# Suffix sums of stick-breaking attention: float32 products replaced by fp32r products of a high and a low part

## The edit

Once, before the loop, VectorE copies the triangle and the tile of ones to fp32r. In each turn ScalarE copies the masked softplus to fp32r (`softplus_high`) behind its copy of the attention output, and VectorE subtracts that from the softplus (`softplus_low`) behind the log attention. TensorE takes the sum of each head from four fp32r products in place of two float32 products, and waits for the low part in place of the softplus.

```diff
+    SPH = sb("softplus_high", [P, 2, 384], 141, F32R)
+    SPLO = sb("softplus_low", [P, 2, 384], 144, F32R)
+    FROM_R = sb("from_r", [P, P], 147, F32R)
+    ONES_R = sb("ones_r", [P, P], 147.5, F32R)
...
         # ScalarE, end of attention_half(k)
+            if k < 8:
+                act.wait_ge(sp_done, k + 1)
+                if k >= 1:
+                    act.wait_ge(sum_ps, k)
+                else:
+                    act.wait_ge(masks_r, 2)
+                act.activation(SPH[:], by_head(SPL, k), ACT.Copy).then_inc(sp_high, 1)
...
         # VectorE, end of attention_half(k)
+            if k < 8:
+                dve.wait_ge(sp_high, k + 1)
+                dve.tensor_tensor(SPLO[:], by_head(SPL, k), SPH[:].bitcast(F32), ALU.subtract).then_inc(sp_low, 1)
...
         # VectorE, once
         dve.wait_ge(y_done, 2)
+        dve.tensor_copy(FROM_R[:], FROM[:]).then_inc(masks_r, 1)
+        dve.tensor_copy(ONES_R[:], ONES[:]).then_inc(masks_r, 1)
         step(35)
...
         # TensorE
         def suffix_sums(k):
-            pe.wait_ge(sp_done, k + 1)
+            pe.wait_ge(sp_low, k + 1)
...
             for h in range(2):
-                pe.matmul(C_PS[:, h, 0:384], FROM[:], by_head(SPL, k)[:, h, :], start=True, stop=False)
-                last = pe.matmul(C_PS[:, h, P:SEQ], ONES[:], by_head(SPL, k)[:, h, SEQ:384], start=False, stop=True)
+                c = C_PS[:, h, 0:384]
+                pe.matmul(c, FROM_R[:], SPH[:, h, :], start=True, stop=False)
+                pe.matmul(c, FROM_R[:], SPLO[:, h, :], start=False, stop=False)
+                pe.matmul(c[:, P:SEQ], ONES_R[:], SPH[:, h, SEQ:384], start=False, stop=False)
+                last = pe.matmul(c[:, P:SEQ], ONES_R[:], SPLO[:, h, SEQ:384], start=False, stop=True)
             last.then_inc(sum_ps, 1)
```

More of the change, by code:

```diff
@@ L305, in build @@
     final_ok = sem("final_ok")
+    masks_r, sp_high, sp_low = sem("masks_r_ok"), sem("softplus_high_done"), sem("softplus_low_done")
     yz_ok, z_silu, y_done = sem("yz_ok"), sem("z_silu"), sem("y_done")
```

## The computation

```python
def stick_breaking_attention(q, k, v):
    """q,k,v: (B, H, S, Dh). A[t,s] = beta_ts * prod_{s<j<t}(1-beta_tj), s<t."""
    ...
    for i in range(s_ // SB_BLOCK):          # two blocks of 128 tokens
        ...
        z = jnp.einsum('bhtd,bhsd->bhts', qb, kb) * scale
        causal = s_idx[None, :] < t_idx[:, None]
        log_1mb = jnp.where(causal, jax.nn.log_sigmoid(-z), 0.0)
        suffix = lax.cumsum(log_1mb, axis=3, reverse=True) - log_1mb
        log_a = jnp.where(causal, jax.nn.log_sigmoid(z) + suffix, -jnp.inf)
        a = jnp.exp(log_a)
        outs.append(jnp.einsum('bhts,bhsd->bhtd', a, vb.astype(jnp.float32)))
```

## The kernel as it stood

| | |
|---|---|
| time, median of 3 | 1871.83 us |
| profiled execution, time | 1871.02 us |
| profiled execution, span of the trace | 1869.3 us |
| mean granted TensorE clock | 0.962 |
| TensorE busy | 1739.2 us (93%) |
| TensorE weight load busy | 1542.0 us (82%) |
| VectorE busy | 1185.9 us (63%) |
| ScalarE busy | 949.2 us (51%) |
| chain that ended last | TensorE 78%, VectorE 14%, ScalarE 5% |

### Its profile

The page is one execution under the profiler, slowest core; times in us unless marked ns, Lnnn a source line. Parts: engine busy times, 40 slices in busy tenths (PEclk is TensorE's granted clock), DMA queues, the critical chain, the costliest instruction groups (busy, mean ns, idle before and its releaser), DMA issues.

```text
span 1869.3 us, 30286 instructions
## 1 busy us (share of the span) xinstructions
PE 1739.2 (93%) x10352; PEld 1542.0 (82%) x10352; DVE 1185.9 (63%) x1751; ACT 949.2 (51%) x1536; POOL 130.1 (7%) x108
## 2 busy tenths in 40 slices
PE   7999999998897899989878899979999999999998
PEld 6887898887686688779768898979999988888887
DVE  5555676476563555456655389996888876666664
ACT  5445535375553544446334454536666655555444
POOL 0000004000000000000001002031222200000000
PEclk9999999999899999989988999989999999999999
DMA  7554443342352455445414354534444456566663
GB/s 255 187 182 156 169 153 110 101 156 90 102 168 67 148 186 185 162 141 173 133 57 168 113 172 154 180 123 147 135 140 141 135 165 193 191 192 192 194 195 125
DMA packets 78814, 286.79 MB, mean 153 GB/s; under 512 B 8864, under 2 KB 9120, under 8 KB 78624
## 3 DMA queue, kind: packets, MB, share of 16 engines
q1 hardware_dynamic: 77888, 282.27, 46.0%
q0 software_dynamic: 864, 3.67, 0.6%
HBM read 284.86 MB, written 1.05 MB: 153 GB/s over the span
## 4 chain that ended last, share of the span: by engine, by line
PE 78%; DVE 14%; ACT 5%; issue 2%; DMA 0%; ACTq 0%; SPq 0%; DVEq 0%
PE ps L1590 24%; PE ps L1592 23%; PE ps L1591 23%; DVE w_low L918 4%; PE ps L2093 3%; ACT w_high L455 1%; DVE digit_hot L1484 1%; DVE xT_low L951 1%; DVE gate_sum L1489 1%; PE ps L1770 1%; DVE xn L941 1%; PE ps L1821 1%; PE ps L1679 0%; PE ps L1939 0%; ACT xn L471 0%
## 5 line engine op out<-in xcount | busy, mean ns | idle before, releaser
L918 DVE TENSOR_TENSOR w_low<-ring,w_high 128x1024 fp32r<-128x1024 f32 x532 | 653.3, 1231 | 437.6 <-ACT w_high L455 436.4
L455 ACT ACTIVATE w_high<-ring 128x1024 fp32r<-128x1024 f32 x532 | 559.4, 1055 | 400.9 <-PE ps L1592 396.7
L1590 PE MATMUL ps<-xT_high,w_high 128*128 128x256 f32 x1600 | 471.4, 295 | 25.9 <-DVE w_low L918 16.5
L1591 PE MATMUL ps<-xT_high,w_low 128*128 128x256 f32 x1600 | 462.7, 289 | 0.0
L1592 PE MATMUL ps<-xT_low,w_high 128*128 128x256 f32 x1600 | 462.2, 289 | 0.0
L1590 PEld LDWEIGHTS ps<-xT_high,w_high 128*128 128x128 f32 x1600 | 317.5, 198 | 30.2 <-DVE w_low L918 19.0
L1591 PEld LDWEIGHTS ps<-xT_high,w_low 128*128 128x128 f32 x1600 | 317.6, 198 | 1.0 <-issue 1.0
L1592 PEld LDWEIGHTS ps<-xT_low,w_high 128*128 128x128 f32 x1600 | 317.2, 198 | 0.0
L1590 PE MATMUL ps<-w_high,xT_high 128*128 128x512 f32 x480 | 193.0, 402 | 11.4 <-DVE w_low L918 5.1
L1590 PE MATMUL ps<-w_high,expert_w_high 128*128 128x512 f32 x512 | 199.9, 390 | 0.0
L1591 PE MATMUL ps<-w_high,expert_w_low 128*128 128x512 f32 x512 | 199.9, 390 | 0.0
(11 more groups left out here) (345 smaller groups left out, 2135.0 us busy)
## 6 DMA issues: line engine op xcount, KB each, us to landing
ring<-in_stream SPq DMA_DIRECT2D x532, 512.0 KB, 3.3
row_gain<-in_rows POOLq DMA_DIRECT2D x4, 512.0 KB, 4.4
h<-in_x SPq DMA_DIRECT2D x2, 512.0 KB, 4.3
mem_sb<-in_mem SPq DMA_DIRECT2D x1, 1024.0 KB, 11.2
keys_sb<-in_keys POOLq DMA_DIRECT2D x1, 1024.0 KB, 5.1
out<-result SPq DMA_DIRECT2D x2, 512.0 KB, 2.6
last_gain<-in_rows POOLq DMA_DIRECT2D x1, 512.0 KB, 5.0
cols<-in_cols SPq DMA_DIRECT2D x1, 78.5 KB, 7.1
```

The costliest lines, as they stand in the source:

```text
L455: act.activation(WH[:, n % SLOTS, :], RING[:, n % SLOTS, :], ACT.Copy).then_inc(w_high, 1)
L918: dve.tensor_tensor(WL[:, n % SLOTS, :], RING[:, n % SLOTS, :], WH[:, n % SLOTS, :].bitcast(F32), ALU.subtract).then_inc(w_split, 1)
L1590: pe.matmul(out, high, w_hi, start=start, stop=False, skip_group_check=True)
L1591: pe.matmul(out, low, w_hi, start=False, stop=False, skip_group_check=True)
```

## Forecast, written ahead of the run

The prediction took a ScalarE-VectorE ring, not TensorE, to bound the attention loop. Terms 5.4 (turns 1 to 6) + 0.5 (turn 0) + 0 (last turn) + 0.4 (mask copies), about 6 us slower, gave 1878 us, between 1871 and 1887.

## Measured

The kernel needs nearly the same time, 0.45% more.

| | before | after |
|---|---|---|
| time, median of 17 runs each | 1871.18 us (1862.03 to 1872.82) | 1878.43 us (1870.30 to 1882.76) |
| ratio to before, with its 95% interval | | 1.0045 [1.0029, 1.0061] |
| profiled execution: time, span | 1871.02, 1869.3 us | 1870.33, 1868.6 us |
| profiled execution: mean granted clock | 0.962 | 0.960 |
| VectorE busy | 1185.9 us | 1195.0 us |

What follows compares the result with a forecast made beforehand.

Steps and rivals of the forecast that it cites:

- the ring of ScalarE and VectorE: Attention loop: output copy, high part, low parts, softplus, log attention, exponential, next copy; a turn takes some 10.5 to 11 us.
- The copy lengthens the ring, the products are off it: Attention loop: ScalarE's added copy lengthens each turn; 8 us less TensorE work in eight turns only lengthens its wait.
- 0.9 us in each of turns 1 to 6: ScalarE's copy of 768 elements, between the output's copy and next high part, adds about 0.9 us a turn, 5.4 us.
- Half a microsecond in turn 0: Loop's first turn: ScalarE's softplus copy lengthens the ring by only 0.5 us.
- VectorE's subtraction: Attention loop: about 0.95 us, runs while ScalarE makes the high part and adds nothing to the ring.
- The last turn is level: Last sums: copy and subtraction ahead of them cost 1.9 us, the sums get about 2 us shorter; net 0.
- The clock as the way to a still slower time: TensorE's waits grow from about 1 to 3 us a turn; if its clock falls, 1885 us and more; no separate chance.
- The two mask copies, 0.4 us where VectorE is full: VectorE's fp32r copies of triangle and ones tile add 0.4 us where VectorE is full.
- Eight products in 0.9 us in place of 2.0 us: TensorE's sums: by columns, eight fp32r products take about 0.9 us a turn in place of 2.0 us.

## Afterwards

### Why the prediction was right, and where its terms were off

The forecast was 1878 us, slower by about 6 us, and the kernel took 1878.43 us, slower by 0.45% or 8.4 us. The main cause is the one that it named: ScalarE's copy of the softplus to its high part stands in the ring of ScalarE and VectorE that sets the length of the attention's turns and lengthens each of turns 1 to 6 by 0.74 us and turn 0 by 1.5 us, while the products that got shorter belong to TensorE, which waits in that loop.

- *The copy lengthens the ring, the products are off it: right.* With the copy alone moved ahead of the exponential, into a stretch in which ScalarE waited for VectorE anyway, the kernel took 0.9999 of the time before [0.9985, 1.0012] and not 1.0045, and turns 1 to 6 were within 0.01 us of those before. With the copy left in place and the sums put back to float32 products it took 1.0041 [1.0028, 1.0053]. So the copy's place makes the turns longer whichever products the sums use, and the shorter products give nothing back there.
- *0.9 us in each of turns 1 to 6: 0.74 us.* The estimate took the duration of one logarithm of this size, 0.85 us. The copy lasts 0.83 us, but ScalarE's next operation starts 0.73 us after it (433.13 and 433.86 us). Six turns cost 4.4 us and not 5.4 us. The Trainium skill, "ScalarE: Activation LUTs", section "What ACT_TABLE_LOAD costs", gives 186 ns + 0.833 ns an element for an operation with immediate scale and bias, and an overlap of about 93 ns between neighbours; for 768 elements that is an estimate of 826 and 733 ns, and the trace agrees.
- *Half a microsecond in turn 0: 1.5 us.* This is the first term that was too small. Before, ScalarE made the turn's first high part (401.05 us) while VectorE was still at the softplus, and VectorE split it at once behind the mask (402.78 us). After, ScalarE waits for the masked softplus to copy it, and both of the turn's high parts come behind that copy (398.16 us, high parts from 398.91 us), so both low parts move back (399.98 us). VectorE's subtraction runs meanwhile (399.04 to 400.0 us) and ends as the first high part does (by its 1.04 us before, an estimate of 399.95 us); it adds at most 0.05 us, as forecast. Moving the copy ahead of the exponential left this turn at 9.17 us, in place of 7.70 us before: it has no exponential and no attention output, so the copy keeps its place in it.
- *The last turn is level: 1.6 us longer.* Here the sums stand on the path, and the forecast set copy and subtraction, 1.9 us ahead of them, against sums 2 us shorter. Copy and subtraction brought them to 2.1 us behind the start of the attention output's copy and not 0.5 us, and they took 2.2 us and not 3.5 us: 0.3 us more, so nearly level, as forecast. The other 1.3 us lie in what TensorE does behind the sums: the weighted values (2.9 us to the log attention and not 2.2 us) and the work ahead of the next ones (5.13 us from the log attention to the end and not 4.53 us). TensorE's clock was 0.50 to 0.56 from 478 to 488 us, and before 0.50 to 0.57 from 476 to 482 us. The forecast had no term for that. With float32 sums that start as early as before (0.5 us) and take as long (3.5 us), but a clock at half for about as long (0.50 from 484 to 492 us), the end was 1.6 us longer as well, so this cost goes with the clock and not with the sums. With the copy moved up the sums started at 0.5 us and took 2.2 us, and at the same lower clock the end was as long as before (17.56 and 17.55 us). Whether the change makes the clock stay low there is not shown: it did so in the one profiled execution of each kernel with a copy.
- *The clock as the way to a still slower time: it came, but small.* The forecast gave 1885 us and more if TensorE's longer waits cost it its clock. The granted clock fell to 0.50, the lower of its two levels (1.2 GHz), from 414 to 418 us and from 438 to 442 us, where before it was 1.00. In two turns TensorE then held up a weight's high part, 0.56 and 0.39 us on top of the copy's 0.74 us. How much the longer wait costs by itself stays open: with the copy out of the ring and TensorE waiting for 15.1 us all the same, the time was 1.0012 of before [0.9992, 1.0032], and the loop of its profiled execution (1877.59 us in all, near the median of 1876.28 us) took 95.5 us, in place of 90.2 us without the wait.
- *The two mask copies, 0.4 us where VectorE is full: not shown.* They take 0.23 and 0.22 us and start at 376.81 and 376.96 us, 17 us ahead of the loop. No run left them out; with them and the early copy the kernel is level with before to within 2.8 us.
- *Eight products in 0.9 us in place of 2.0 us: 1.2 us in place of 1.8 us.* By columns the products would take just under 1 us. The eight weight loads between them start 0.11 to 0.18 us apart and were left out of the estimate; that they stretch the products is likely, but not shown. Off the path it changes nothing.

In sum, the loop of the profiled execution grew by 1.5 us in turn 0, 4.4 us by the copy in turns 1 to 6, 0.95 us by TensorE at its lower clock in two of them and 1.6 us at the end: 8.4 us. The forecast's terms add up to 6.3 us: the copy was counted 1.0 us too high and the mask copies' 0.4 us are not seen in the loop, while turn 0 was 1.0 us, the clock 0.95 us and the end 1.6 us too low. The mechanism of the forecast, the copy's place ahead of the weights' high parts, makes 5.9 us of the 8.4 us; that the forecast of 1878 us and the median of 1878.43 us lie so close is in part luck, as these errors partly cancel and the median, 7.25 us above the one before, shows less than the ratio's 8.4 us.

### What to carry to other kernels

Before an operand is split into high and low parts for faster products, look at who waits for whom in that loop: if TensorE waits there, its saving is worth nothing and each added copy costs its full step on the engine that sets the turn. Where such a copy stands in an engine's program matters more than its length: 0.83 us cost 0.74 us a turn behind one operation and 0.01 us two operations earlier, in time in which ScalarE waited anyway. And count the first and the last turn of a software pipeline by themselves, since what is hidden in the middle lies open there.

### What the runs showed of the hardware that was not expected

TensorE's clock went to half in the middle of the loop once its waits grew. In the changed kernel it had been idle for 3.47 us ahead of the sums at 411.53 us and was granted 0.50 from 414 to 418 us, while it was busy throughout; before the change, waits of about 1 us in these turns left it at 1.00. The Trainium skill, "TensorE: Matmul & The Clock Gate", section "What's actually happening", says that the throttled state is the default and that activity releases it; the trace agrees, as the 1.00 came back while TensorE worked. A fall of the clock need not cost time in such a loop: with the copy left in place and float32 sums, the clock was 0.52 from 428 to 432 us, and that turn took 11.75 us, as the one with the same work from 442.45 us on did, whose clock was 1.00 up to 452 us. The same binary also spread over 12 us from run to run (1870.3 to 1882.8 us), at mean granted clocks between 0.960 and 0.952, so a single pair of profiles of these two kernels can show the wrong sign: here the slower kernel's profiled execution was the shorter one.
